# Token blocks scaled and split pair by pair beside the modulation units, in an eight-core layer kernel

### Which function is being tuned?

```python
mod = silu(c) @ w_mod + b_mod              # (1, 3*1024); the same with c_ctx for the context
shift, scale, gate = split(mod, 3)
h  = rms(x,   norm_gain) * (1 + scale)   + shift       # 512 latent tokens x 1024
hc = rms(ctx, norm_gain) * (1 + scale_c) + shift_c     # 256 context tokens x 1024
# from here on everything is a product of h or hc with columns of w_in
k, v, i, f, b = (cat(hc, h) @ w for w in (w_k, w_v, w_i, w_f, w_b))   # all tokens
q, hq, zA, zH, gA, gH = (h @ w for w in ...)                          # own tokens
o_a = differential_attention(q, k, v)                  # 8 heads, two softmax maps each
o_h = bidirectional_gated_scan(hq, f, b, i)            # 8 heads, states of 128 x 128
y   = (g_a * (y_a @ w_ba) + g_h * (y_h @ w_bh)) @ w_o
out = x + gate * y
```

### What was edited?

The tables in `small` are put in a new order and read in two transfers, the first of 210 columns ahead of everything, the rest behind the first gate's unit; each token pair's transfer is issued just ahead of one of the first three weight units. The last two modulation units (`WHOLE`) are not split: TensorE reads them raw as a 32-bit moving operand with the 32-bit condition as the stationary one. GpSimd's part of the splitting of `h` goes to VectorE, and GpSimd copies `hown` out of `hT` instead, which the first own product waits for. The calls of all four engines in the opening are set in a new order in which the blocks of a pair are scaled and split once that pair's modulation is there, and the last modulation join comes after the first block of the first gate. The last two units split in the opening are those of `hq`, 0 and 1.

```diff
-               ("gk", DH), ("ident", P), ("sel", TOK), ("cosl", 4 * DH), ("sinl", 4 * DH),
-               ("coso", TOK), ("sino", TOK), ("parts", 2), ("pairs", P), ("rot", P), ("mf", NEAR), ("mb", NEAR)):
+for _n, _w in (("cc", 2 * KB), ("bm", 3 * KB), ("ng", KB), ("lb", 4 * HEADS), ("parts", 2), ("ident", P),
+               ("gH", 1), ("gA", 1), ("gq", 1), ("gk", DH), ("sel", TOK), ("cosl", 4 * DH), ("sinl", 4 * DH),
+               ("coso", TOK), ("sino", TOK), ("pairs", P), ("rot", P), ("mf", NEAR), ("mb", NEAR)):
     SMALL[_n] = slice(_at, _at + _w)
     _at += _w
 SMALL_COLS = _at
+SMALL_FIRST = SMALL["gH"].start
...
+WHOLE = MOD[6:]
 TAIL = units_of("v", "wbh", "wba", "wo")
 OWN = MOD + units_of("hq", "q", "zH", "zA", "gA", "gH") + TAIL
...
+SPLIT = [n for n, (m, u) in enumerate(UNITS) if m in ("f", "b", "k") or ((m, u) in OWN and (m, u) not in WHOLE)]
 FIRST_TAIL = SPLIT.index(UNITS.index(TAIL[0]))
...
-            eng.wait_ge(h_odd if k % 2 else h_even, k // 2 + 1)
+            eng.wait_ge(h_lo, k + 1)
...
-            sp.dma_start(small[:], a["small"]).then_inc(small_in, 16)
-
-            for i in range(TILES // 2):
+            sp.dma_start(small[:, 0:SMALL_FIRST], a["small"][:, 0:SMALL_FIRST]).then_inc(small_in, 16)
+
+            def tokens_load(i):
                 sp.dma_start(xt[:, 2 * i:2 * i + 2, :],
                              a["tokens"][2 * i * P:(2 * i + 2) * P, :].rearrange("(t p) d -> p t d", p=P)
                              ).then_inc(x_in[i], 16)
+
             for n in range(len(UNITS)):
+                if n < TILES // 2:
+                    tokens_load(n)
                 before = BEFORE[n]
                 if before is not None:
                     if before in SPLIT:
                         lo_wait(sp, SPLIT.index(before))
+                    elif UNITS[before] in WHOLE:
+                        sp.wait_ge(prod_ready, OWN.index(UNITS[before]) + 1)
                     elif before in PLAIN:
                         sp.wait_ge(plain_used, PLAIN.index(before) + 1)
                     else:
                     sp.wait_ge(sum_ready, KB if RAW[n] == RING else 2 * KB)
                 sp.dma_start(raw_unit(n).rearrange("p k c -> p (k c)"), unit_source(n)).then_inc(raw_in[RAW[n]], 16)
                 if UNITS[n] == ("f", 0):
+                    sp.dma_start(small[:, SMALL_FIRST:], a["small"][:, SMALL_FIRST:]).then_inc(tables_in, 16)
                     sp.dma_start(masks[:], a["masks"]).then_inc(masks_in, 16)
                     sp.dma_start(lamq[:], a["lam"].rearrange("p (i d) -> p i d", d=DH)).then_inc(lam_in, 16)
...
                 o = OWN.index((what, u))
                 m = split_index(what, u)
+                if (what, u) == ("hq", 0):
+                    pe.wait_ge(own_ready, 1)
                 lo_wait(pe, m)
                 if o >= 2:
                     pe.wait_ge(prod_copied, o - 1)
...
             def mod_product(u):
                 o = OWN.index(("mod", u))
+                if o >= 2:
+                    pe.wait_ge(prod_copied, o - 1)
+                if ("mod", u) in WHOLE:
+                    n = index("mod", u)
+                    raw_wait(pe, n)
+                    for k in range(KB):
+                        last = mm(ps[3 + o % 2][0:2, 0:UC], cc[:, k, :], wraw[RAW[n]][:, k, :],
+                                  start=(k == 0), stop=(k == KB - 1))
+                    last.then_inc(prod_ready, 1)
+                    return
                 m = split_index("mod", u)
                 lo_wait(pe, m)
-                if o >= 2:
-                    pe.wait_ge(prod_copied, o - 1)
                 dst = ps[3 + o % 2][0:4, 0:UC]
                 for k in range(KB):
...
+                    return hT[:, k, part, :].rearrange("p (a b) -> p a b", b=TC)[:, 0::2, :]
+                w = split_buffer(split_index("f", h))
+                last = mm3(ps[0].rearrange("p (a b) -> p a b", b=TC), w[:, 0, k, 0:P], w[:, 1, k, 0:P],
+                           toks(0), toks(1), k == 0, k == KB - 1)
+                if k == KB - 1:
+                    last.then_inc(f_ready, 1)
+
+            def first_gate(k):
+
+                if k == 0:
+                    lo_wait(pe, split_index("f", 0))
+                h_wait(pe, k)
+                gate_f_block(0, k)
+
             def gate_f_logits(h):
-                m = split_index("f", h)
-                lo_wait(pe, m)
-                if h > 0:
-                    pe.wait_ge(f_copied, h)
...
+            x_transposes(1)
             pe.wait_ge(sc_ready, 1)
-            for o, (_, u) in enumerate(MOD):
-                mod_product(u)
-                if o == 0:
-                    x_transposes(4)
-                    x_transposes(5)
-                if o > 0:
-                    mod_join(MOD[o - 1][1])
-            mod_join(MOD[-1][1])
+            mod_product(MOD[0][1])
+            x_transposes(2)
+            mod_join(MOD[0][1])
+            x_transposes(3)
+            mod_product(MOD[1][1])
+            x_transposes(4)
+            mod_join(MOD[1][1])
+            x_transposes(5)
+            mod_product(MOD[2][1])
+            mod_product(MOD[3][1])
+            mod_join(MOD[2][1])
+            mod_join(MOD[3][1])
+            mod_product(MOD[4][1])
+            mod_product(MOD[5][1])
+            mod_join(MOD[4][1])
+            mod_product(MOD[6][1])
+            mod_join(MOD[5][1])
+            mod_product(MOD[7][1])
+            mod_join(MOD[6][1])
+            first_gate(0)
+            mod_join(MOD[7][1])
+            for k in range(1, KB):
+                first_gate(k)
             def key_block(i):
...
-                act.wait_ge(x_in[t // 2], 16)
-                link(f(sqx[:], xt[:, t, :], ACT.Square, accum_out=ssx[:, t:t + 1]))
-                if t % 2:
-                    act.sem_inc(ssx_ready, 1)
+
+            def squares(i):
+                act.wait_ge(x_in[i], 16)
+                for t in (2 * i, 2 * i + 1):
+                    link(f(sqx[:], xt[:, t, :], ACT.Square, accum_out=ssx[:, t:t + 1]))
+                act.sem_inc(ssx_ready, 1)
             def xT_copy(t):
                 act.wait_ge(xT_ready, t + 1)
...
-                    xT_copy(5)
-                if m >= 2:
-                    prod_copy(*MOD[m - 2])
+            def mod_hi(o):
+                split_hi(split_index(*MOD[o]))
+
+            squares(0)
+            mod_hi(0)
+            squares(1)
+            mod_hi(1)
+            prod_copy(*MOD[0])
+            squares(2)
+            mod_hi(2)
+            prod_copy(*MOD[1])
+            mod_hi(3)
+            xT_copy(4)
+            xT_copy(5)
             modulate(0)
+            mod_hi(4)
+            prod_copy(*MOD[2])
+            prod_copy(*MOD[3])
+            mod_hi(5)
             modulate(1)
-            prod_copy(*MOD[-2])
+            prod_copy(*MOD[4])
             modulate(2)
-            prod_copy(*MOD[-1])
             modulate(3)
-            split_hi(n_mod)
-            for k in range(4, KB):
-                modulate(k)
-            for m in range(n_mod + 1, n_mod + SLOTS):
-                split_hi(m)
+            prod_copy(*MOD[5])
+            split_hi(split_index("f", 0))
+            split_hi(split_index("hq", 0))
+            prod_copy(*MOD[6])
+            modulate(4)
+            modulate(5)
+            prod_copy(*MOD[7])
+            modulate(6)
+            modulate(7)
+            split_hi(split_index("hq", 1))
             act.wait_ge(lb_ready, 1)
             f(om[:], lbd[:], ACT.Sigmoid).then_inc(om_ready, 1)
...
-            def h_upper(k):
+            def h_parts(k):
                 dve.wait_ge(h_ready, k + 1)
-                v.tensor_copy(hown[:, k, 0, :], htmp[:, k % 4, 0:TOK])
                 v.tensor_copy(hT[:, k, 0, :], htmp[:, k % 4, :]).then_inc(h_hi, 1)
-
-            def h_lower_odd(k):
-                if k % 2:
-                    dve.wait_ge(h_hi, k + 1)
-                    v.tensor_tensor(hown[:, k, 1, :], htmp[:, k % 4, 0:TOK], hown[:, k, 0, :].bitcast(F32), ALU.subtract)
-                    v.tensor_tensor(hT[:, k, 1, :], htmp[:, k % 4, :], hT[:, k, 0, :].bitcast(F32),
-                                    ALU.subtract).then_inc(h_odd, 1)
+                dve.wait_ge(h_hi, k + 1)
+                v.tensor_tensor(hT[:, k, 1, :], htmp[:, k % 4, :], hT[:, k, 0, :].bitcast(F32),
+                                ALU.subtract).then_inc(h_lo, 1)
             def x_diag(i):
...
+            def mod_lo(o):
+                split_lo(split_index(*MOD[o]))
             x_diag(0)
-            x_diag(1)
+            mod_lo(0)
             xT_copy(0)
             xT_copy(1)
-            x_diag(2)
-            split_lo(0)
+            x_diag(1)
+            mod_lo(1)
             xT_copy(2)
             xT_copy(3)
-            for m in range(1, len(MOD)):
-                split_lo(m)
-                if m == 4:
-                    mod_finish(0)
+            x_diag(2)
+            mod_lo(2)
+            mod_finish(0)
+            mod_lo(3)
```

(119 more changed lines are left out.)

4 lines of the change are left out of this document (removed).

### What does the profiler show before the change?

One profiled execution on the slowest core, in us unless ns is written; L12 is line 12 of the kernel. 1 busy time (PEld: TensorE's weight loads), 2 busy tenths in 40 slices (PEclk: granted clock), 3 DMA queues, 4 the chain that ended last, 5 costly groups with the idle time before them and its releaser, 6 DMA issues.

```text
span 520.2 us, 8818 instructions; the slowest of 8 cores (515.4 to 520.2 us)
## 1 busy us (share of the span) xinstructions
PE 475.5 (91%) x3224; PEld 427.6 (82%) x3224; DVE 335.1 (64%) x488; ACT 240.7 (46%) x334; POOL 93.6 (18%) x84
## 2 busy tenths in 40 slices
PE   0798389899999999999999999998999999989787
PEld 0775369798998888989989999996888988779777
DVE  1497995877668799688295757476563212486763
ACT  2687816832543544444263635264323102657561
POOL 0201410000000010000569761433000000024230
PEclk9999699999999999999999999999999999989798
DMA  7989146634344433546203131300314042867750
GB/s 223 335 300 312 44 130 258 220 123 161 122 179 148 161 122 122 201 163 222 103 25 140 43 121 55 108 1 1 110 54 163 21 162 82 261 224 228 254 167 20
DMA packets 12601, 76.60 MB, mean 147 GB/s; under 512 B 1360, under 2 KB 1808, under 8 KB 4880
## 3 DMA queue, kind: packets, MB, share of 16 engines
q1 hardware_dynamic: 12560, 76.05, 42.5%
HBM read 75.79 MB, written 0.26 MB: 146 GB/s over the span
## 4 chain that ended last, share of the span: by engine, by line
PE 75%; DVE 10%; issue 5%; ACT 4%; DMA 4%; POOL 1%; ACTq 0%; DVEq 0%; SPq 0%; POOLq 0%
PE PS L433 15%; PE PS L434 14%; PE PS L435 14%; PE PS L446 6%; PE PS L447 6%; DVE wsplit L1085 3%; PE PS L514 3%; PE PS L498 3%; PE PS L588 2%; PE PS L715 2%; PE PS L578 2%; DMA xt<-tokens 2%; DMA wraw_more<-w_units 2%; PE PS L530 2%; PE PS L577 2%
## 5 line engine op out<-in xcount | busy, mean ns | idle before, releaser
L1085 DVE TENSOR_TENSOR wsplit<-wraw,wsplit 128x2048 fp32r<-128x2048 f32 (+1 forms) x57 | 114.9, 2025 | 40.9 <-ACT wsplit L807 39.8
L807 ACT ACTIVATE wsplit<-wraw 128x2048 fp32r<-128x2048 f32 (+1 forms) x58 | 97.3, 1679 | 14.8 <-DMA wraw<-w_units 12.4
L433 PE MATMUL PS<-hT,wsplit 128*128 128x512 f32 (+1 forms) x192 | 70.9, 369 | 7.9 <-DVE wsplit L1085 7.8
L434 PE MATMUL PS<-hT,wsplit 128*128 128x512 f32 (+1 forms) x192 | 69.1, 360 | 0.0
L435 PE MATMUL PS<-hT,wsplit 128*128 128x512 f32 (+1 forms) x192 | 69.0, 359 | 0.0
L433 PE MATMUL PS<-wsplit,hT 128*128 128x256 f32 x192 | 55.3, 288 | 0.0
L435 PE MATMUL PS<-wsplit,hT 128*128 128x256 f32 x192 | 54.3, 283 | 0.0
L434 PE MATMUL PS<-wsplit,hT 128*128 128x256 f32 x192 | 54.3, 283 | 0.0
L446 PE MATMUL PS<-wsplit,hown 128*128 128x256 f32 x192 | 47.1, 285 | 1.7 <-DVE wsplit L1085 1.7
L433 PEld LDWEIGHTS PS<-hT,wsplit 128*128 128x128 f32 x192 | 37.0, 193 | 14.1 <-issue 9.2
L447 PE MATMUL PS<-wsplit,hown 128*128 128x256 f32 x192 | 46.1, 280 | 0.0
(11 more groups left out here) (253 smaller groups left out, 1044.6 us busy)
## 6 DMA issues: line engine op xcount, KB each, us to landing
wraw<-w_units SPq DMA_DIRECT2D x54, 1024.0 KB, 6.5
wraw<-w_f SPq DMA_DIRECT2D x8, 512.0 KB, 4.6
wraw<-w_b SPq DMA_DIRECT2D x8, 512.0 KB, 3.6
xt<-tokens SPq DMA_DIRECT2D x3, 1024.0 KB, 13.0
wraw_more<-w_units SPq DMA_DIRECT2D x3, 1024.0 KB, 10.4
wraw_tail<-w_units SPq DMA_DIRECT2D x3, 1024.0 KB, 7.5
small<-small SPq DMA_DIRECT2D x1, 810.5 KB, 6.7
xo<-x_own SPq DMA_DIRECT2D x1, 256.0 KB, 6.3
```

Source lines behind the costliest of these rows:

```text
L433: mm(dst, xh, yh, start=first, stop=False)
L434: mm(dst, xh, yl, start=False, stop=False)
L807: f(split_buffer(m)[:, 0, :, 0:w], raw_unit(n), ACT.Copy).then_inc(hi_ready, 1)
L1085: v.tensor_tensor(s[:, 1, :, 0:w], raw_unit(n), s[:, 0, :, 0:w].bitcast(F32), ALU.subtract).then_inc(lo_dve, 1)
```

### What were the times without the change?

| | value |
|---|---|
| time, median of 3 (lowest, highest) | 523.77 us (522.48, 524.12) |
| profiled execution: its time, span of its slowest core | 521.75 us, 520.2 us |
| spans of the 8 cores | 515.4 to 520.2 us |
| TensorE / VectorE / ScalarE / GpSimd busy | 475.5 / 335.1 / 240.7 / 93.6 us |
| TensorE busy in 0 to 80 us / 80 to 160 us | 51.55 us / 77.65 us |
| DMA between 26 and 45 us, typical slice | about 330 GB/s, busy share over 0.9 |
| first gate's last product starts | 68.81 us |
| `small` (all tables) on the chip | 7.8 us |
| issue of the last modulation unit, and of the two units after the first gate's | 35.35 us, 41.95 us |

### What was predicted before the run?

The prediction took ScalarE's order, waiting for `hq`'s first unit until about 50 us, as the new limit. The second gate at 67.5 instead of 75.70 us gave 8 us, less a little for later waits: 516.3 us, range 512.5 to 520.5.

### What happened to the run time?

About level: a run takes 0.47% less time than it did.

| | before | after |
|---|---|---|
| time, median of 20 runs each | 523.84 us | 521.69 us |
| ratio after to before, with its 95% interval | | 0.9953 (0.9940 to 0.9967) |
| profiled execution: its time, span of its slowest core | 521.75, 520.2 us | 521.6, 520.1 us |
| first join of `hq`, mean of the 8 cores (72.58 to 75.05 before, 68.08 to 74.14 after) | 73.74 us | 71.48 us |

The kernel became faster by 0.47%, worked out as 523.84 x 0.0047 = 2.5 us, and not by the 7.5 us of the forecast; 521.69 us lies outside the range. Executions in which the cores of one die ran slower together are left out of the ratio.

The account below looks back on a forecast made before the run.

Parts of the forecast that it names:

- a gain in the opening pass to the end nearly whole: TensorE is saturated from about 75 us on, so an earlier start of that stage should shorten the total almost equally.
- ScalarE's wait for `hq`'s unit as the new limit: Opening, ScalarE: `hq`'s upper half stands ahead of two modulation copies and blocks 4 to 7; unit lands near 48 to 50 us.
- the last modulation join and finish done at 57 us: Opening: from 50 us, 2 us split, two copies and two blocks to 55.5, then join and finish to 57 us.
- 5.5 us from the first gate's end to the second gate: First gate done at 62 us; both `hq` products and the tables then bring the second gate to about 67.5 us.
- the deferred tables worth 2.1 us: Opening DMA: about 700 of 810.5 KB of tables come later, worth some 2.1 us at 330 GB/s.
- the unsplit last pair save ScalarE and VectorE work at a price of TensorE's time: Last modulation units skip ScalarE and VectorE (1.9 and 2.3 us each); 32-bit products take at most 4.5 us, against 1.8.
- GpSimd's subtractions collide with VectorE's: Splitting `h`: VectorE's block subtraction took 2.57 us beside GpSimd's, 0.95 without; three collisions cost 4.9 us, GpSimd's four blocks add 3.8.

### Why the direction was right and the size wrong

The measured outcome is 2.5 us instead of 7.5 us. The main cause is the order of ScalarE's and VectorE's calls: ScalarE waits for the raw unit of `hq`, 4.58 us on the mean of the cores, ahead of the last two modulation copies and of blocks 4 to 7, which do not need it. With both halves of that unit's split moved behind the last modulation copy and finish, the kernel ran at a ratio of 0.9907 to the kernel before instead of 0.9953, so it was 2.4 us faster than the changed kernel and 4.9 us faster than the kernel before. A second cost is the hand-over of the core's own tokens: their copy on GpSimd holds back the first product of `hq`, and with VectorE writing them the ratio was 0.9921, 1.7 us faster. The two come to 4.1 us beside the 5.0 us between forecast and measurement, if they add up, which no run tried. They are not two parts of that gap, though: the prediction had counted on a wait for the unit until 50 us, and the kernel before lost as much in the hand-over.

Against the prediction's own times the start of the second gate in the slowest core, 74.50 us instead of 67.5 us, came 7.0 us late: 3.1 us because `hq`'s upper half started at 53.13 us and not at 50, 1.1 us up to the finish of the last modulation pair, 0.5 us in the blocks behind it, 0.4 us in the end of the first gate and 1.9 us from there to the second. (The slowest core before had it at 75.70 us; on the mean of the cores it came 2.5 us earlier than before.)

1. The prediction had a gain in the opening pass to the end nearly whole. Right in the main. The mean start of the first join of `hq` (the four products of 64 columns at the opening's end) moved by 2.26 us and the time by 2.5 us; with `hq`'s split moved it was 5.71 us and 4.9 us. But the two profiled executions differ by only 1.0 us in the mean span of their cores, since after the change all eight cores ran a stretch at the lower clock between 80 and 120 us (0.948 granted on the mean) and two did before (0.984). Whether the earlier start brings that about was not tested.
2. It had ScalarE's wait for `hq`'s unit as the new limit, over at 50 us. The mechanism was right, as the run with that split moved shows; its size was off, and this is the step that failed first. The upper half started at 53.13 us in the slowest core, at 48.58 to 53.77 us in the others and at 51.33 us on the mean. Its transfer was issued at 42.52 us, no earlier than before (41.95 us), because the queue waits for VectorE's split of an earlier unit, which stands behind token work in its order and ended at 42.46 us, and it took 10.46 us behind the gate's unit, 0.7 MB of tables and 0.24 MB of masks and `lamq`.
3. It had the last modulation join and finish done at 57 us. Wrong. VectorE worked in program order through `hq`'s lower half and two blocks, and finished the last pair only at 61.2 us; ScalarE stood idle 3.51 us for it. The blocks were done at 66.0 instead of 61.3 us. With `hq`'s split moved on both engines this wait was 0.80 us.
4. It had 5.5 us from the first gate's end to the second gate. It took 7.4 us in the slowest core, and had taken 6.5 us in the kernel before: 1.63 us of waiting for GpSimd's last copy, where before it was 1.67 us of waiting for VectorE's split of `hq`, and the products of `hq` in part at the lower clock (in three of the eight cores, in one before). No reason was given for less than the 6.5 us, and the wait for GpSimd was not priced at all.
5. It had the deferred tables worth 2.1 us. About half: with all tables read in front again the kernel was 1.2 us slower, and the wait for `hq`'s unit 2.01 us shorter. What a transfer gives up at the front it takes where it is put.
6. It had the unsplit last pair save ScalarE and VectorE work at a price of TensorE's time. Right. The eight products of a unit took 3.62 us against its upper estimate of 4.5 us. Splitting that pair again made the kernel 2.8 us slower. The Trainium skill (FP8 and Floating Point Precision, TensorE Precision Notes) tells of true FP32 as four passes through the array. The trace agrees: 8 products in four passes are twice the passes of 16 products in one, and they took 3.62 us against 2.0 us for the 16 products in halves (42.14 to 44.17 us before; the prediction had 1.8 us).
7. It had GpSimd's subtractions collide with VectorE's, so that one engine alone is faster. Right. With the even blocks back on GpSimd the kernel was 3.2 us slower (ratio 1.0014). The Trainium skill (SBUF — State Buffer, Who interferes with whom) has a VectorE instruction with two inputs in SBUF contend with a GpSimd instruction that reads SBUF, the later one blocked by the earlier. The traces agree: before, GpSimd's subtraction started at 51.03 us and ended at 52.89 us, and VectorE's started at 51.13 us and ended 0.8 us after it.

So three parts of the change work, worth 2.8, 3.2 and 1.2 us when each is undone alone, and the order of the calls gives 2.4 us back. These are single edits and need not add up.

What stays open: how much of the gap lies behind the opening, in the lower clock between 80 and 120 us; and whether moving the tables behind `hq`'s unit helps, where the wait fell by 2.65 us and the time, with a ratio of 0.9947 (0.9926 to 0.9967), moved by less than its interval. Nor was it tested what a stretch at the lower clock in front of the 32-bit products costs: in the slowest core of the changed kernel the 32 products of the third modulation pair, most of them at the lower clock, took 6.5 us (39.68 to 46.16 us), where the same 32 took 4.0 us in two stretches before, and the 32-bit products, which the last two copies wait for, come right behind them.

### What carries over to other kernels?

When calls of several in-order engines are interleaved, list for each call what it waits for and when that arrives, and put a call that waits for a late transfer behind the calls that the chain needs first; in this kernel the split of one unit, on two engines, cost 2.4 us. Do it on every engine of the chain, since an engine's idle time beside a late transfer is not free when the next call of the chain comes from another engine's order. And a small copy given to GpSimd is cheap only while VectorE works on nothing long in SBUF beside it, so it should not be the last thing before TensorE's next product.

### What did the runs show of the hardware that was not expected?

- A GpSimd copy of 128x128 took 0.29 us with nothing of VectorE's beside it, or only instructions of 0.15 us. Started 0.2 us after a VectorE instruction it took 0.49 us beside a cast of 0.55 us, 1.16 us beside a subtraction of 1.22 us and 2.22 us beside one of 2.28 us, in all eight cores, and each time it ended some 0.15 us after the VectorE instruction:

```profile
48.15 1.22 DVE L1144 TENSOR_TENSOR wsplit<-wraw,wsplit 128x1024 fp32r<-128x1024 f32 x1
48.36 1.16 POOL L1529 CAST hown<-hT 128x128 fp32r<-128x128 f32 x1 [1.04 <-DVE hT L1187]
```

  The contention thus works both ways: VectorE waits for GpSimd (item 7 above) and GpSimd for VectorE, whichever starts second.
- A VectorE cast of 128x768 has only one input, and still took 1.73 us instead of 0.56 us beside a GpSimd subtraction, ending 0.4 us after it (61.72 to 63.45 us against 61.23 to 63.04 us, in the kernel with the even blocks back on GpSimd).
- TensorE's granted clock fell to the lower of its two levels (1.2 instead of 2.4 GHz) in stretches of the opening around which TensorE had waited. In the slowest core of the changed kernel it waited 0.63, 0.60 and 1.63 us between 64.0 and 68.8 us, and the products of `hq` then took 5.4 us (68.75 to 74.14 us); in the kernel before it waited 1.67 us at one place and they took 4.2 us (70.87 to 75.05 us). Over 68 to 76 us the granted clock of these cores was 0.79 of full speed after and 1.00 before. In five of the eight cores of the changed kernel these products ran at the full clock, and four of the five had waited 1.6 us for them too, so the waits alone do not settle it. With the own tokens written by VectorE these products started 0.31 us after the start of the gate's last product, instead of 1.97 us, and took 4.11 us instead of 4.53 us on the mean of the cores.
